# A mixer stage's convolution pipeline: from five phases two deep to three phases one at a time, drained before the gates

### What does this kernel compute?

```python
u = rmsnorm(h, g_mix[i])
proj = u @ w_in[i]
q, k, v, z, xbc, dt_raw, g_a, g_s = jnp.split(proj, offsets, axis=-1)
...
out_a = attn @ w_attn_br[i]
xbc = jax.nn.silu(causal_depthwise_conv(xbc, conv_w[i], conv_b[i])).astype(f32)
xs, bm, cm = jnp.split(xbc, [D_INNER, D_INNER + SSM_GROUPS * D_STATE], axis=-1)
...
y = ssd_chunked(xh, dt, a_neg, bm.reshape(...), cm.reshape(...))
y = (y + d_skip[i][:, None] * xh).reshape(b, s, D_INNER)
y = rmsnorm(y * jax.nn.silu(z), g_ssd[i], SSM_NORM_EPS)
out_s = y @ w_ssd_br[i]
merged = jax.nn.sigmoid(g_a) * out_a + jax.nn.sigmoid(g_s) * out_s
```

### Which lines change?

A convolution stage (`conv4`) has three phases instead of five: ScalarE's tanh moves into the phase of the last taps, and VectorE's product and ScalarE's copy share the third. The conv lane is no longer widened to two stages, so one stage runs at a time. Before the first gate unit's first sub, the conv lane is drained: all phases left are listed at once. The gate units end in the one tile TA instead of the two tiles Z, and waits are changed to match.

```diff
--- before.py
+++ after.py
@@ -155,9 +155,9 @@
         gens=[2] + [attn1_stage(t, LATE if t == 1 else 0) for t in range(8)] + [1, stage("cums", 0, 2)])
     for i in range(12):
         add("w_in", 0, 16, 3584 + 256 * i, "U1", "ev_xbc", i, mode="full" if i < FULL_XBC else "turn",
-            gens2=([2] if i == 0 else []) + [stage("conv4", i, 5)] + ([stage("dt", 0, 2)] if i == 0 else [1] if i == 11 else []))
+            gens2=[stage("conv4", i, 3)] + ([stage("dt", 0, 2)] if i == 0 else []))
     for i in range(8):
-        add("w_in", 0, 16, 6688 + 256 * i, "U1", "ev_ga", i, mode="turn", before=("side",) if i == 0 else (),
+        add("w_in", 0, 16, 6688 + 256 * i, "U1", "ev_ga", i, mode="turn", before=("all",) if i == 0 else (),
             gens=[stage("ssd", g, 6) for g in range(4)] if i == 0 else (), pace=2)
         add("w_attn_br", 0, 8, 256 * i, "AT", "ev_oa", i, mode="turn", pace=2)
     for i in range(8):
@@ -334,7 +334,10 @@
                 nf += 1
         if k == 0 and (len(ms) == 2 or ms[0] == u.turn[0]):
             for what in u.before:
-                if what == "side":
+                if what == "all":
+                    conv.drain()
+                    side.drain()
+                elif what == "side":
                     side.drain()
                 elif what == "conv":
                     while conv.todo or conv.live:
@@ -1243,8 +1246,6 @@
         def ev_oa(n, u):
             if u.i:
                 e.wait_ge(oa_d.sem, u.i)
-            else:
-                e.wait_ge(c4_d.sem, c4_d.at(11, "tc"))
             far_half(u, TB[:, :, :])
 
         def seed(i, _):
@@ -1329,13 +1330,12 @@
                 af(DSE, DSE, ACT.Exp).then_inc(cum_a.sem)
 
         def conv4(i, ph):
-
-            if ph == 2:
+            if ph == 1:
                 e.wait_ge(c4_d.sem, c4_d.at(i, "k3m1"))
                 if i == 0:
                     e.wait_ge(sq_d.sem, 8)
                 af(TB[:, :, :], TA[:, :, :], ACT.Tanh, scale=0.5).then_inc(c4_a.sem)
-            elif ph == 4:
+            elif ph == 2:
                 e.wait_ge(c4_d.sem, c4_d.at(i, "tc"))
                 dst = XS[:, 2 * i:2 * i + 2, :] if i < 8 else BCT[:, 2 * (i - 8):2 * (i - 8) + 2, :]
                 af(dst, TC[:, :, :], ACT.Copy, scale=0.5).then_inc(c4_a.sem)
@@ -1371,14 +1371,12 @@
             i = u.i
             if i == 0:
                 e.wait_ge(A["AT"].lo_made.sem, 8)
-            if i < 2:
-                e.wait_ge(c4_d.sem, c4_d.at(10 + i, "k3m1"))
-            else:
-                e.wait_ge(ga_a.sem, i - 1)
-            z = Z[i % 2][:, :, 30:286]
-            far_half(u, z)
+                e.wait_ge(c4_d.sem, c4_d.at(11, "tc"))
+            else:
+                e.wait_ge(ga_a.sem, i)
+            far_half(u, TA[:, :, :])
             e.wait_ge(ga_d.sem, ga_d.at(i))
-            af(MG[:, 2 * i:2 * i + 2, :], z, ACT.Tanh, scale=0.5).then_inc(ga_a.sem)
+            af(MG[:, 2 * i:2 * i + 2, :], TA[:, :, :], ACT.Tanh, scale=0.5).then_inc(ga_a.sem)
 
         def ev_z(n, u):
             i, x = u.i, A["YH"]
@@ -1386,13 +1384,13 @@
                 e.wait_ge(z_d.sem, z_d.at(i - 2, "a"))
                 e.wait_ge(z_a.sem, i - 1)
             else:
-                e.wait_ge(ga_a.sem, ga_a.at(6 + i))
+                e.wait_ge(c4_d.sem, c4_d.at(10 + i))
             far_half(u, Z[i % 2][:, :, 30:286])
             e.wait_ge(z_d.sem, z_d.at(i, "z"))
             if i:
                 e.wait_ge(z_d.sem, z_d.at(i - 1, "tc"))
             else:
-                e.wait_ge(c4_d.sem, c4_d.at(11, "tc"))
+                e.wait_ge(ga_a.sem, ga_a.at(7))
             af(TA[:, :, :], Z[i % 2][:, :, 30:286], ACT.Tanh, scale=0.5).then_inc(z_a.sem)
             e.wait_ge(z_d.sem, z_d.at(i, "tc"))
             if i:
@@ -1940,12 +1938,11 @@
 
         def conv4(i, ph):
             z = Z[i % 2]
-            if ph > 1:
-                if ph == 3:
-                    e.wait_ge(c4_a.sem, c4_a.at(i, "th"))
-                    if i:
-                        e.wait_ge(c4_a.sem, c4_a.at(i - 1, "out"))
-                    stt(TC[:, :, :], TB[:, :, :], 1.0, TA[:, :, :], ADD, MUL).then_inc(c4_d.sem)
+            if ph == 2:
+                e.wait_ge(c4_a.sem, c4_a.at(i, "th"))
+                if i:
+                    e.wait_ge(c4_a.sem, c4_a.at(i - 1, "out"))
+                stt(TC[:, :, :], TB[:, :, :], 1.0, TA[:, :, :], ADD, MUL).then_inc(c4_d.sem)
                 return
             if ph == 0:
                 if i:
@@ -2006,9 +2003,8 @@
 
         def ev_ga(n, u):
             i = u.i
-            z = Z[i % 2][:, :, 30:286]
-            join_halves(u, z)
-            tt(z, z, two(rb(0)), MUL).then_inc(ga_d.sem)
+            join_halves(u, TA[:, :, :])
+            tt(TA[:, :, :], TA[:, :, :], two(rb(0)), MUL).then_inc(ga_d.sem)
 
         def ev_oa(n, u):
             o = MG[:, 2 * u.i:2 * u.i + 2, :]
```

### Where does the old version spend its time?

How to read it: one execution, slowest core, us unless ns; L and a number is a source line. 1 busy time by engine, 2 the same in 40 slices (tenths; PEclk the granted TensorE clock), 3 DMA queues, 4 the chain that set the end, 5 groups by cost and what they waited for, 6 DMA issues and landing times.

```text
span 2865.6 us, 41391 instructions
## 1 busy us (share of the span) xinstructions
PE 2782.1 (97%) x16658; PEld 2436.2 (85%) x16658; DVE 1952.9 (68%) x2822; ACT 1373.1 (48%) x2044; POOL 40.8 (1%) x76
## 2 busy tenths in 40 slices
PE   7999998999999999999999999996999999999997
PEld 6888887888888888888888889985888888888886
DVE  7448675757766665566656778776688775577764
ACT  5335554544454443444454542345555554455542
POOL 0310000000000000000000000000000000000000
PEclk9999999999999999999999999997999999999998
DMA  6547443555655656656556665532355556555563
GB/s 221 147 139 229 152 148 126 191 187 180 198 179 189 193 178 195 191 186 196 184 187 193 187 191 166 160 111 96 120 166 194 198 180 198 188 180 199 181 196 127
DMA packets 148095, 503.49 MB, mean 176 GB/s; under 512 B 17280, under 2 KB 24560, under 8 KB 147648
## 3 DMA queue, kind: packets, MB, share of 16 engines
q1 hardware_dynamic: 140944, 488.30, 52.9%
q0 software_dynamic: 3312, 5.89, 0.7%
q10 hardware_dynamic: 3648, 6.66, 0.6%
HBM read 496.55 MB, written 7.41 MB: 176 GB/s over the span
## 4 chain that ended last, share of the span: by engine, by line
PE 91%; DVE 5%; ACT 2%; issue 1%; DMA 0%; ACTq 0%; SPq 0%; DVEq 0%
PE PS L771 90%; ACT wh L1181 1%; DVE CC L1730 1%; DVE H L1730 0%; DVE TC L1730 0%; DVE TA L1722 0%; ACT TB L1181 0%; DVE RB L1773 0%; DMA raw<-in_w_in 0%; DVE SQA L1722 0%; PE PS L1106 0%; ACT SX2b L1181 0%; DVE Z L1722 0%; DVE wl L1722 0%; DVE BIGt L1730 0%
## 5 line engine op out<-in xcount | busy, mean ns | idle before, releaser
L1722 DVE TENSOR_TENSOR wl<-raw,wh 128x1024 fp32r<-128x1024 f32 (+1 forms) x884 | 1031.0, 1195 | 486.1 <-ACT wh L1181 484.7
L1181 ACT ACTIVATE wh<-raw 128x1024 fp32r<-128x1024 f32 (+1 forms) x884 | 885.5, 1031 | 525.6 <-PE PS L771 457.0
L771 PE MATMUL PS<-CHt,wh 128*128 128x512 f32 x2816 | 885.9, 395 | 1.5 <-DVE wl L1722 1.5
L771 PE MATMUL PS<-BIGt,wh 128*128 128x512 f32 (+1 forms) x2368 | 671.9, 369 | 4.0 <-DVE TA L1722 1.6
L771 PEld LDWEIGHTS PS<-CHt,wl 128*128 128x128 f32 x2816 | 529.0, 188 | 124.8
L771 PE MATMUL PS<-AHt,wh 128*128 128x512 f32 (+1 forms) x1984 | 603.9, 386 | 18.0 <-DVE wl L1722 14.5
L771 PE MATMUL PS<-CHt,wl 128*128 128x256 f32 x2816 | 553.5, 278 | 0.0
L771 PEld LDWEIGHTS PS<-BIGt,wl 128*128 128x128 f32 x2080 | 391.8, 188 | 78.9
L771 PE MATMUL PS<-BIGt,wl 128*128 128x256 f32 x2080 | 434.4, 279 | 0.0
L771 PEld LDWEIGHTS PS<-CHt,wh 128*128 128x128 f32 x2816 | 429.3, 189 | 1.9 <-issue 1.8
L771 PEld LDWEIGHTS PS<-AHt,wl 128*128 128x128 f32 x1856 | 352.2, 190 | 75.9
(11 more groups left out here) (286 smaller groups left out, 1642.8 us busy)
## 6 DMA issues: line engine op xcount, KB each, us to landing
raw<-in_w_up SPq DMA_DIRECT2D x264, 512.0 KB, 4.4
raw<-in_w_in SPq DMA_DIRECT2D x232, 512.0 KB, 4.1
raw<-in_w_down SPq DMA_DIRECT2D x132, 512.0 KB, 4.0
raw<-in_w_gate SPq DMA_DIRECT2D x88, 512.0 KB, 4.4
raw<-in_w_down SPq DMA_DIRECT2D x56, 384.0 KB, 3.4
raw<-in_w_ssd_br SPq DMA_DIRECT2D x32, 512.0 KB, 4.4
raw<-in_w_o SPq DMA_DIRECT2D x32, 512.0 KB, 4.3
raw<-in_w_ple_gate SPq DMA_DIRECT2D x32, 512.0 KB, 4.1
```

What stands on the lines that cost most here:

```text
L771: return e.matmul(o, l, r, start=start, stop=stop, skip_group_check=True)
L1181: return e.activation(o, x, f, **k)
L1722: return e.tensor_tensor(o, x, y, op)
```

### What were the times without the change?

| what | value |
|---|---|
| time, median of 3 runs | 2867.35 us (2867.0 to 2867.37) |
| the profiled execution | 2867.37 us, span of its records 2865.6 us |
| TensorE matmul busy | 2782.1 us, 97% of the span |
| VectorE busy | 1952.9 us, 68% |
| ScalarE busy | 1373.1 us, 48% |
| chain that ended last, on TensorE | 91% |
| mean granted TensorE clock | 0.986 of full |

### What was expected?

The prediction took TensorE to bound the stage; a 4 us stall at the drain plus 0.9 us where full units give way to split ones made 4.9 us, giving 2872 us, range 2867.5 to 2877.5.

### Did it help?

New time over old: 1.0072, so slower.

The changed kernel takes 2888.7 us (median; 2888.1 to 2889.73) against 2867.36 us (2867.0 to 2871.54) of the kernel before on the same chip: ratio 1.0072, 95% interval 1.006 to 1.0084. It is slower by some 21 us, outside the predicted range.

A forecast was written before the change was run, and what follows sets the result against it.

The forecast's parts named there:

- TensorE bounds this stage, and nothing but 0.8 us can be won: From 100 to 438 us TensorE idles once, for 0.8 us, and is otherwise busy, so only that wait could be won.
- The convolution units cost nothing but 0.9 us where full units give way to split ones: At the change from full to split units, the later order may lengthen the 0.8 us wait by about as much again.
- The dt stage's steps make the lane a stage late, so that two stages are left to drain: Behind the last convolution unit VectorE has nearly all of stages 10 and 11, about 4.6 us each; drain ends near 288.0.
- The drain stalls TensorE for 4 us: Attention projection's second sub: TensorE out of work near 289.9, first gate unit's join ending near 293.9, a 4 us stall.
- The tile TA for Z costs nothing: Gate units ending in one tile TA instead of Z: no cost, as gate units lie 17 us apart.
- The strongest way to the other side, a lower clock behind the stall, 2876 us: Behind the stall, a lower granted clock or second bank wait costs another 4 us, slower by 0.3%; no separate chance given.

### Why was the prediction wrong?

The prediction was 2872 us (2867.5 to 2877.5), likeliest no difference beyond 0.2%; the changed kernel took 2888.7 us, slower by 0.7%.

The main cause is the merging of five phases into three. With the three phases put alone into the kernel before, it took 2885.05 us against 2870.78; by the traces that is 15.5 of the 21.0 us that the stage loses. Most of the rest is the late start, which leaves one more stage to drain: without it the changed kernel took 2882.63 us instead of 2888.7. In the five phases each operation stands one phase behind the operation on the other engine that it needs, so the needed result is mostly there when the queue gets to it. In the three, ScalarE's tanh stands in the phase of VectorE's last taps, and ScalarE's copy in that of VectorE's product. ScalarE reaches the tanh early, waits 5.5 us, and its next split waits with it; VectorE then waits 1.65 us for that split. Two such waits and 9.67 us of VectorE's own work make 12.97 us to a unit, where TensorE needs 11.17: a stage that TensorE bound is now bound by two engines in turn. With one of the two handovers merged the round was 11.84 us (copy with product) or 11.24 us (tanh with taps), and the time 2874.39 and 2874.94 us against 2868.95. The wait in the queue is read from the traces; a kernel in which the split alone is put ahead of the waiting tanh was not tried.

Step by step:

- **TensorE bounds this stage, and nothing but 0.8 us can be won.** Right of the kernel before, and nothing was won; in the changed kernel TensorE no longer bounds the stage.
- **The convolution units cost nothing but 0.9 us where full units give way to split ones.** This is the step that failed. The prediction read VectorE's 16.83 of 20.00 us against TensorE's 20.00 as room to spare, and worked the new order through for the drain alone. In the five split units before the drain the changed kernel falls 13.7 us behind by VectorE's joins, and TensorE is 9.9 us late when it starts the attention projection. Where full units give way to split ones, TensorE's wait for the low parts of the weights grew from 0.8 to 3.0 us, not to 1.7. Busy time has no room for a wait in a queue: VectorE's busy time fell in the changed kernel, to 13.37 of 20.00 us from 270 to 290 us, while the chain through it and ScalarE had become slower than TensorE.
- **The dt stage's steps make the lane a stage late, so that two stages are left to drain.** Right: in the trace two tanhs, two products and two copies run in a row, and the drain ends at 302.3, 11.5 us behind the last convolution unit's join at 290.8.
- **The drain stalls TensorE for 4 us.** It was 8.0 us, twice that. The drain's own length was right: 10.2 us from the first taps at 292.15 to its end, where 10.1 had been reckoned. TensorE's store of work was not: the last convolution unit's join started 6.4 us ahead of TensorE's first sub of the attention projection (290.82 to 297.25), before 10.3 us ahead (276.60 to 286.86), as VectorE had fallen behind TensorE. With five phases, as late and drained in the same way, the first gate unit's join came 16.6 us behind the last convolution unit's, as in the changed kernel, but that unit's join started 10.3 us ahead, and the wait was 4.2 us. So the failed step came back here: 3.8 us less in store, 3.8 us more to wait. The drain with the gates in TA, on time and with five phases, took 2869.62 us against 2870.78, no difference.
- **"The tile TA for Z costs nothing."** Borne out, together with the drain, by that same run; TA alone was not tried. The distance given for it was off: the joins of the first two gate units start 19.8 us apart in the trace before, not 17.
- **The strongest way to the other side, a lower clock behind the stall, 2876 us.** It came, and fell short of the loss by 12.7 us: in and behind the 8.0 us wait the clock was granted at 0.50 and 0.57 in the two stretches from 305 to 315 us, the lower of the two levels (1.2 of 2.4 GHz) for most of them. The sub that had waited took 5.28 us where two such subs took 5.57 before, and with what follows it 2.9 us were lost to the clock, where 4 had been reckoned.

Two pages of the Trainium skill bear on this. The page "DVE: scalar operands, raw-bit mode, write accounting and state across instructions", section "Flops that outlive an instruction", says that VectorE's queue is one in-order queue. The trace agrees for VectorE: its product at 286.21 us starts only behind the low part at 285.06 that waited 1.65 us, though the tanh that it needs had ended at 284.08. It shows the same of ScalarE: the split at 283.99 us starts only behind the tanh at 283.45 that waited 5.54 us. The page "TensorE: Matmul & The Clock Gate", Part 1, says that the clock gate lets through half of the pulses or all of them. The trace agrees: the granted clock is 0.50 in each microsecond from 307 to 314 us and 1.00 from 315 us on, and pairs of 512-column matmuls take 1.05 us behind the stall and 0.64 us some 7 us later.

Where TensorE lost the time, in us against the kernel before: how late it starts the attention projection (counted from the first convolution unit's end), the stall ahead of the projection's second sub (beyond the 2.79 us of the first), and what is lost from there to the next gate unit's first matmul, where the clock was lowered:

| kernel | late at the projection | stall | behind it | sum |
|---|---|---|---|---|
| the changed kernel | 9.9 | 8.1 | 2.9 | 21.0 |
| the changed kernel without the late start | 9.0 | 3.6 | 1.7 | 14.3 |
| before, with the three phases alone | 9.2 | 4.6 | 1.7 | 15.5 |
| before, with five phases, a late start and the drain | 0.9 | 4.3 | 2.4 | 7.7 |
| before, with the drain and TA alone | 0.0 | 0.4 | 0.1 | 0.5 |

The sums are the lateness of the SSD stage, to 0.1 us. So the three phases make nearly all of the first column. At the stall the two causes meet: the three phases leave TensorE less in store, and the late start leaves one more stage to drain. These are single traces; the times say the same, with 2882.63 us without the late start and 2876.38 us with five phases, both against 2870.78.

### What carries over to other kernels?

Where one written order feeds in-order queues, count for each engine not its busy time but its round: its own work and, for every operation that follows another engine's operation within the same slot, the wait of whatever stands behind it. An empty slot between an operation and its follower on another engine cost this kernel latency and no throughput: the five phases ran at TensorE's pace, and taking the slots out made a round of 11.17 us one of 12.97 although no engine got more work. A wait of TensorE can cost more than its length, through the clock behind it: here 2.9 us on top of 8.0.

### What did the runs show of the hardware?

A stall of TensorE was dearer than its length. With five phases, a late start and the drain, it waited 4.2 us, the clock was 0.53 and 0.79 in the two stretches of 5 us in which the wait ended and that followed, and 2.4 us more were lost behind the wait. With the tanh alone moved into the phase of the last taps, the wait at the same place was 0.8 us, the clock stayed at 1.00 and 0.1 us was lost behind it. A handover by itself is cheap: the tanh starts 0.03 us after the last taps' end (281.75 + 1.67 = 283.42, start at 283.45). What costs is the work that stands behind the waiting instruction.
